# Layer-0 opening in five uneven column groups, with the shift sums moved to TensorE

## The diff under test

The 16 tiles are grouped as 3, 4, 4, 3 and 2, and the slices of `ada_w` and `w_in` are laid out for that. The shift sums become row matmuls on TensorE, like the scale sums: the condition is spread with zeros between its copies (`CZ`), so that scale sums land in even rows and shift sums in odd rows of the same accumulator, and `columns` reads both with one matmul per tile. `shift` on VectorE is gone. The order of loads and of work on all engines in the opening is new; the bias pieces all run in the first two groups. Further on, `rotate` and some `ada` units change places. `steps`, `keep_bias`, `rooted` and `lo` do what they did.

```diff
+GROUPS = ((0, 3), (3, 4), (7, 4), (11, 3), (14, 2))
+LAST = len(GROUPS) - 1
+def row_tiles(n): return 8 if n == 2 else 4
...
     c[:, C_BLK:C_BLK + 4] = i[:, None] // 32 == np.arange(4)[None, :]
-    c[:, C_LEAD] = i % 32 == 0
+    c[:, C_LEAD:C_LEAD + 2] = i[:, None] % 32 == np.arange(2)[None, :]
...
-        for g in range(4):
-            scale_unit(g, 0)
-            if g:
-                weight_unit(2, g - 1)
-            scale_unit(g, 1)
-            scale_unit(g, 2)
+        for g, (_, n) in enumerate(GROUPS):
+            count = KT // row_tiles(n)
+            for i in range(count - 1):
+                scale_unit(g, i)
             weight_unit(0, g)
+            scale_unit(g, count - 1)
             weight_unit(1, g)
-            scale_unit(g, 3)
-        weight_unit(2, 3)
...
-        for n, count in enumerate((0, 1, 1, 1, 2, 1, 1, 2)):
+        for n, count in enumerate((1, 1, 1, 2, 1, 2, 1, 1)):
...
-            n = 4 * g + i
+            n, u = m.shift_at(g, i), m.scales[g][i]
             if n >= RING:
-                wait("shift_step", ("used", n - RING))
-            sp.dma_start(m.PRO[:, n % RING, :], t["ada_open"][SH1, g, i]).then_inc(m.pro_full[n % RING], 16)
+                wait("shift_used", n - RING)
+            sp.dma_start(m.PRO[:, n % RING, 0:u.nk * u.cols], t[f"ada_open{g}"][SH1, i]).then_inc(m.pro_full[n % RING], 16)
...
         def row_kept(g):
-            wait("row_used", ("row", g))
-            m["row_kept"].tick(A(m.ROWS, m.PS[:, 6, :], ACT.Copy), g)
+            n = P * GROUPS[g][1]
+            wait("shift_used", m.shift_at(g, len(m.scales[g]) - 1))
+            m["row_kept"].tick(A(m.ROWS[:, 0:n], m.PS[:, 6, 0:n], ACT.Copy), g)
...
 
         c0, c1, c2 = m.even_in[:3]
-        for g in range(4):
+        for g in range(LAST + 1):
             if g:
                 hi(c2.w[g - 1])
             hi(c0.w[g])
-            hi(c1.w[g])
             row_kept(g)
             opened(g)
-        hi(c2.w[3])
+            hi(c1.w[g])
+        hi(c2.w[LAST])
...
-        def scale_rows(g, i):
-
-            u = m.scales[4 * g + i]
+        def cond_rows(k, src, odd, start, stop):
+
+            return mm(m.PS[32 * (k % 4):32 * (k % 4) + 32, 6, 0:src.shape[-1]], m.CZ[:, k, odd:odd + 32], src, start=start, stop=stop)
+
+        def mod_rows(g, i):
+
+            u, n = m.scales[g][i], m.shift_at(g, i)
             pe.wait_ge(m.raw_full[u.s % RING], 16 * (u.s // RING + 1))
             if g and i == 0:
                 wait("row_kept", g - 1)
...
+            pe.wait_ge(m.pro_full[n % RING], 16 * (n // RING + 1))
+            for k in range(u.nk):
+                ins = cond_rows(u.kt + k, m.PRO[:, n % RING, u.cols * k:u.cols * k + u.cols], 1, False, u.kt + k >= KT - 4)
+            m["shift_used"].tick(ins, n)
 
         def columns(g):
 
             wait("row_kept", g)
...
+            if g < 2:
+                wait("bias_kept", (2, 5)[g])
+            both = m.PS[:, 7, 0:2 * KT].rearrange("p (s k) -> p s k", k=KT)
+            at, n = GROUPS[g]
+            for j in range(n):
+                ins = mm(both[:, :, at + j], m.ROWS[:, P * j:P * j + P], m.CON[:, C_LEAD:C_LEAD + 2], start=True, stop=True)
             m["columns"].tick(ins, g)
 
         c0, c1, c2 = m.even_in[:3]
...
+        bias_piece(0)
+        wait("cond_spaced", 0)
+        mod_rows(0, 0)
+        bias_piece(1)
+        x_raw(0)
+        x_raw(1)
+        mod_rows(0, 1)
+        spread_both()
+        bias_piece(2)
+        mod_rows(0, 2)
+        x_raw(2)
+        x_raw(3)
+        mod_rows(0, 3)
+        columns(0)
+        for g in range(1, LAST):
+            four = GROUPS[g - 1][1] == 4
+            opening_unit(c0, g - 1)
+            mod_rows(g, 0)
+            if g == 1:
+                bias_piece(3)
+            opening_unit(c1, g - 1, (0, 1))
+            mod_rows(g, 1)
+            if g == 1:
+                bias_piece(4)
+            opening_unit(c1, g - 1, (2, 3) if four else (2,))
+            mod_rows(g, 2)
+            if g == 1:
+                bias_piece(5)
+            if four:
+                opening_unit(c2, g - 1, (0,))
+            mod_rows(g, 3)
+            opening_unit(c2, g - 1, (1,) if four else (0,))
             columns(g)
+            opening_unit(c2, g - 1, (2, 3) if four else (1, 2))
+        opening_unit(c0, LAST - 1)
+        mod_rows(LAST, 0)
+        opening_unit(c1, LAST - 1)
+        mod_rows(LAST, 1)
+        opening_unit(c2, LAST - 1, (0,))
+        columns(LAST)
+        opening_unit(c2, LAST - 1, (1, 2))
         for c in (c0, c1, c2):
-            opening_unit(c, 3)
+            opening_unit(c, LAST)
...
-        out_unit(1, 2, 1)
-        values(11)
+        out_unit(1, 2, 1, lambda: values(11))
...
-        def shift(g, i):
...
+        def spaced():
+
+            link(V.memset(m.CZ, 0.0))
+            wait("silu_done", "cond")
+            m["cond_spaced"].tick(V.tensor_copy(m.CZ[:, :, 0:34:2], m.COND[:].unsqueeze(2).to_broadcast([P, KT, 17])), 0)
...
-        wait("silu_done", "cond")
-        shift(0, 0)
         steps(0)
-        shift(0, 1)
+        spaced()
+        steps(1)
+        keep_bias(0)
+        steps(2)
         inverse_root(("norm", 0), 2, D)
         for tb in range(2):
             ins = TS(m.DG[:, tb, :], m.ID, m.RS[:, 3, tb:tb + 1], None, ALU.mult)
         m["diag_ready"].tick(ins, 0)
-        shift(0, 2)
+        keep_bias(1)
         wait("spread_done", 0)
         link(V.tensor_copy(m.RSP, m.PS[:, 5, 0:T]))
         rooted(0)
         rooted(1)
-        lo(m.even_in[0].w[0])
-        shift(0, 3)
+        c0, c1, c2 = m.even_in[:3]
+        keep_bias(2)
+        lo(c0.w[0])
         rooted(2)
         rooted(3)
-        lo(m.even_in[1].w[0])
         opened(0)
-        steps(1)
-        c0, c1, c2 = m.even_in[:3]
-        for g in range(1, 4):
-            shift(g, 0)
+        lo(c1.w[0])
+        for g in range(1, LAST + 1):
+            if g == 1:
+                steps(3)
             lo(c2.w[g - 1])
-            shift(g, 1)
-            keep_bias(2 * g - 2)
-            if g < 3:
-                steps(2 * g)
-            shift(g, 2)
+            if g == 1:
+                keep_bias(3)
+                steps(4)
+                steps(5)
+                keep_bias(4)
             lo(c0.w[g])
-            keep_bias(2 * g - 1)
-            if g < 3:
-                steps(2 * g + 1)
-            shift(g, 3)
+            if g == 1:
+                keep_bias(5)
+            opened(g)
             lo(c1.w[g])
-            opened(g)
-        lo(c2.w[3])
+        lo(c2.w[LAST])
...
         lo(mla[5])
+        rotate()
         cmp_add(0)
-        rotate()
         lo(mla[6])
+        ada(mla_ada[5][0])
         cmp_add(1)
-        for u in mla_ada[5]:
-            ada(u)
+        ada(mla_ada[5][1])
...
```

More of the change, by code:

```diff
@@ L44, with row_tiles @@
 C_ID, C_UT, C_ONE, C_NEG, C_THR, C_INV, C_CM, C_CN = 0, 128, 256, 384, 512, 513, 545, 575
-C_BLK, C_LEAD, C_STACK, C_GROUP = 605, 609, 610, 642
-C_ALL = 646
+C_BLK, C_LEAD, C_STACK, C_GROUP = 605, 609, 611, 643
+C_ALL = 647
+GROUPS = ((0, 3), (3, 4), (7, 4), (11, 3), (14, 2))
+LAST = len(GROUPS) - 1
+def row_tiles(n):
+    return 8 if n == 2 else 4
 V_C, V_MIX, V_FFN, V_QN, V_KVN, V_FQ, V_FK, V_PK = 0, 16, 48, 80, 84, 88, 89, 90
@@ L109, in up @@
         return np.stack([tiled(w[layer], quads, 512).transpose(1, 0, 2, 3).reshape(4, -1, 2048) for layer in range(2)])
+    opening = {}
+    for g, (at, n) in enumerate(GROUPS):
+        opening[f"ada_open{g}"] = np.stack([tiled(a["ada_w"][0], [D * seg + P * at], P * n, row_tiles(n))[0] for seg in (SH1, SC1)])
+        opening[f"even_open{g}"] = tiled(even[P * at:P * at + P * n], range(0, 1536, 512), 512, n)[:, 0]
     return {
-        "even_in": tiled(even, [512 * i + 24 * (i > 4) for i in range(7)], 512), "even_gates": tiled(gates, [0], 88, KT)[0, 0],
+        **opening, "even_in": tiled(even, [512 * i + 24 * (i > 4) for i in range(3, 7)], 512), "even_gates": tiled(gates, [0], 88, KT)[0, 0],
         "even_out": tiled(a["even_w_out"][0], wide, 512),
@@ L116, in laid_out @@
         "fox_out": tiled(a["fox_w_out"][0], wide, 512),
-        "ffn_1": up(a["ffn_w1"]), "ffn_3": up(a["ffn_w3"]), "ffn_2": np.stack([tiled(a["ffn_w2"][layer], wide, 512) for layer in range(2)]),
-        "ada_open": np.stack([tiled(a["ada_w"][0], range(D * seg, D * seg + D, 512), 512) for seg in (SH1, SC1)])}
+        "ffn_1": up(a["ffn_w1"]), "ffn_3": up(a["ffn_w3"]), "ffn_2": np.stack([tiled(a["ffn_w2"][layer], wide, 512) for layer in range(2)])}
 class Unit:
@@ L383, in rows @@
             return [(w[k], per, n, per * k) for k in range(w.shape[0])]
-        self.prologue, self.scales = [], []
+        self.prologue, self.scales = [], [[] for _ in GROUPS]
         opening = [[], [], []]
         def scale_unit(g, i):
-            self.scales.append(plan.unit("r", vec=(0, SC1), kt=4 * i, kt0=512 * g))
-            self.prologue += [self.scales[-1], ("shift", g, i)]
+            n = GROUPS[g][1]
```

(126 more changed lines are left out.)

8 lines of the change are left out of this document (3 added, 5 removed).

## The computation

```python
cond = silu(c)                                     # (1, 2048)
mod = cond @ ada_w[0] + ada_b[0]                   # (1, 6 * 2048)
sh1, sc1, g1, sh2, sc2, g2 = split(mod, 6)
h = rmsnorm(x, norm_mix[0]) * (1.0 + sc1) + sh1    # (256, 2048)
p = h @ w_in                                       # w_in (2048, 3672)
# p feeds native sparse attention and latent attention (with rope);
# then x = x + g1 * (concat(o_nsa, o_mla) @ w_out)
```

## The kernel as it stood

| what | before |
|---|---|
| median of 3 runs | 2502.98 us (2500.63 to 2506.07) |
| profiled execution, its own time | 2503.7 us |
| span of that execution | 2501.9 us |
| mean granted TensorE clock | 0.985 |
| busy: TensorE, VectorE, ScalarE | 2421.1, 1701.3, 1029.8 us |
| the same as shares of the span | 97%, 68%, 41% |
| DMA, mean over the span | 255 GB/s |
| DMA, mean over the first 150 us | 350 GB/s |

### Profiler output for the unedited kernel

One profiled execution on the slowest core, in us unless ns is written; L12 is line 12 of the kernel. 1 busy time (PEld: TensorE's weight loads), 2 busy tenths in 40 slices (PEclk: granted clock), 3 DMA queues, 4 the chain that ended last, 5 costly groups with the idle time before them and its releaser, 6 DMA issues.

```text
span 2501.9 us, 29147 instructions
## 1 busy us (share of the span) xinstructions
PE 2421.1 (97%) x11664; PEld 1985.2 (79%) x11664; DVE 1701.3 (68%) x1352; ACT 1029.8 (41%) x981; POOL 13.4 (1%) x29
## 2 busy tenths in 40 slices
PE   5899799999999999999999999999999999999998
PEld 3678688778878887888888888888788888888886
DVE  6878977886776667666767666677766554445446
ACT  2234435443433333343545444545433333433334
POOL 0000000000000000000000000000000000000000
PEclk8899989999999999999999999999999999999999
DMA  9879866867886878778746555788678655555553
GB/s 372 354 278 357 314 255 237 309 234 253 313 321 236 304 253 314 257 271 310 252 162 240 214 207 208 277 310 303 230 266 309 222 194 184 187 193 191 186 193 125
DMA packets 89413, 637.68 MB, mean 255 GB/s; under 512 B 10192, under 2 KB 11088, under 8 KB 12640
## 3 DMA queue, kind: packets, MB, share of 16 engines
q1 hardware_dynamic: 87376, 627.35, 68.7%
q0 software_dynamic: 1360, 6.33, 0.7%
q10 hardware_dynamic: 576, 2.59, 0.3%
HBM read 634.10 MB, written 2.13 MB: 254 GB/s over the span
## 4 chain that ended last, share of the span: by engine, by line
PE 84%; DVE 8%; DMA 3%; issue 3%; ACT 2%; SPq 0%; DVEq 0%; ACTq 0%
PE PS L1175 25%; PE PS L1177 25%; PE PS L1176 25%; DVE WLO L1923 2%; DVE ACC L1936 1%; ACT WHI L693 1%; DMA PRO<-in_ada_open 1%; DVE ACC L2042 1%; PE PS L1253 1%; PE PS L1760 1%; DMA RAW<-in_ada_open 1%; PE PS L1344 1%; PE PS L1345 1%; PE PS L1346 0%; PE PS L1805 0%
## 5 line engine op out<-in xcount | busy, mean ns | idle before, releaser
L1175 PE MATMUL PS<-WHI,AHI 128*128 128x512 f32 x2024 | 794.9, 393 | 3.5 <-DVE WLO L1923 1.5
L1177 PE MATMUL PS<-WHI,ALO 128*128 128x512 f32 x2024 | 788.4, 390 | 0.0
L1176 PE MATMUL PS<-WLO,AHI 128*128 128x512 f32 x2024 | 787.6, 389 | 0.0
L1923 DVE TENSOR_TENSOR WLO<-RAW,WHI 128x2048 fp32r<-128x2048 f32 (+2 forms) x217 | 492.2, 2268 | 313.1 <-ACT WHI L693 313.0
L693 ACT ACTIVATE WHI<-RAW 128x2048 fp32r<-128x2048 f32 (+2 forms) x217 | 411.9, 1898 | 671.9 <-PE PS L1177 503.4
L2525 DVE TENSOR_TENSOR WLO<-RAW,WHI 128x2048 fp32r<-128x2048 f32 x174 | 398.8, 2292 | 351.0 <-ACT WHI L1016 351.0
L1016 ACT ACTIVATE WHI<-RAW 128x2048 fp32r<-128x2048 f32 x174 | 333.7, 1918 | 577.8 <-PE PS L1177 559.8
L1175 PEld LDWEIGHTS PS<-WHI,AHI 128*128 128x128 f32 x2024 | 380.1, 188 | 85.4 <-DVE WLO L2525 3.8
L1177 PEld LDWEIGHTS PS<-WHI,ALO 128*128 128x128 f32 x2024 | 379.9, 188 | 79.7
L1176 PEld LDWEIGHTS PS<-WLO,AHI 128*128 128x128 f32 x2024 | 380.3, 188 | 76.6
L1175 PE MATMUL PS<-WHI,GHI 128*128 128x512 f32 x864 | 340.6, 394 | 5.6 <-DVE WLO L1923 4.7
(11 more groups left out here) (341 smaller groups left out, 1720.3 us busy)
## 6 DMA issues: line engine op xcount, KB each, us to landing
RAW<-in_ffn SPq DMA_DIRECT2D x264, 1024.0 KB, 5.0
RAW<-in_ada_w SPq DMA_DIRECT2D x160, 1024.0 KB, 5.3
RAW<-in_fox_in SPq DMA_DIRECT2D x64, 1024.0 KB, 5.0
RAW<-in_even_in SPq DMA_DIRECT2D x28, 1024.0 KB, 7.2
RAW<-in_ada_open SPq DMA_DIRECT2D x16, 1024.0 KB, 8.9
PRO<-in_ada_open SPq DMA_DIRECT2D x16, 1024.0 KB, 11.1
RAW<-in_even_out SPq DMA_DIRECT2D x16, 1024.0 KB, 7.0
RAW<-in_fox_out SPq DMA_DIRECT2D x16, 1024.0 KB, 6.0
```

Of the source, the lines that this page charges most:

```text
L1175: mm(dst(tb), xh, whi[:, k, :], start=first and k == 0, stop=False)
L1176: mm(dst(tb), xh, wlo[:, k, :], start=False, stop=False)
L1177: ins = mm(dst(tb), xl, whi[:, k, :], start=False, stop=last and k == nk - 1)
L1923: TT(m.w_view(m.WLO, u), m.w_view(m.RAW, u), m.w_view(m.WHI, u).bitcast(F32), ALU.subtract).then_inc(m["lo_ready"].sem, 1)
```

## On the chip

Faster: a run takes 0.77% less time than it did.

The changed kernel took 2484.66 us (median of 4 runs, 2483.92 to 2485.39), beside 2504.22 us before (4 runs): a ratio of 0.9923, 95% interval 0.9911 to 0.9935, or 19.6 us faster. The forecast was 2483.

A forecast was written before the change was run, and what follows sets the result against it. The prediction took the opening to be held by its loads and the order of work around them, with VectorE's shift sums freeing slots late. Sum: 2503 - 19 (opening) - 1 (moved units) = 2483 us, range 2472 to 2493.

The forecast's parts named there:

- The cause in the opening: Opening: VectorE's 45 us of shift sums free load slots late; the change takes them off VectorE.
- the landing of the opening's last byte: Opening before the change: the last byte could land near 118 us at 422 GB/s, but landed at 133.5.
- The opening's term: Opening: claimed to end near 140 us instead of near 159.5, 19 us gained.
- The re-placed work: Moved rotation and adaLN units: can shorten waits such as the 5.0 us load at 366 us; counted 1 us.
- an earlier start with three tiles: First group of the opening: its first product starts near 33 us instead of 45.4.
- 36 matmuls instead of 72 behind the last columns: End of the opening: the last group leaves 36 matmuls instead of 72 behind its columns.
- up to 22 us of TensorE: Opening: shift sums as row matmuls add up to 22 us on TensorE; joined column matmuls give back a few.
- The slower side: Opening: TensorE stalls at each group and stays at half clock, ending near 170 us, kernel 2513 us; chance 0.04.

## Looking back

### Why the total was right, and two of its terms were not

**The cause in the opening held, its path only in part.** The forecast said that VectorE's 45 us of shift sums free the load slots late and so hold the opening, and that taking them off lets it run closer to the loads. With three of four of these multiply-adds left out of the old kernel, order and groups unchanged, the opening ended at 149.0 us instead of 158.8. That is the main cause: 9.8 of the 15.0 us that the opening gave. The path was in part another. In the old kernel TensorE waited for no load from 40 us to the end of the opening: it waited 4.8 us for the shift sums themselves, 6.4 for the low parts of the modulated tiles and 4.7 for the copied rows; with the sums thinned out the first of these waits was gone and the others were 4.6 and 4.7. The chain of waits of the old kernel shows how a group border then looked (start, duration, what):

```profile
103.59 0.67 DVE ACC L2042
104.28 0.76 DVE ACC L2042
105.06 0.76 DVE ACC L2042
105.85 0.76 DVE ACC L2042
106.66 1.87 PE PS L1426 x8
108.53 1.86 PE PS L1410 x8
110.45 0.77 PE PS L1344
111.22 0.43 PE PS L1345
```

Four multiply-adds end a group, TensorE waits for them, and afterwards its column and row matmuls and the first products run at half clock. Only in the last group does the chain pass through a load. Its issue waited for a slot that a weight's low part on VectorE freed, and sums follow it:

```profile
119.83 2.30 DVE WLO L1923
122.15 0.33 SPq L569
122.52 1.22 SPq L565
123.78 9.70 DMA PRO<-in_ada_open
133.51 0.76 DVE ACC L2042
```

The forecast took 133.5 us for the landing of the opening's last byte; it is that of the last shift load, and one weight of the opening was issued behind it, at 126.7 us. A border in the changed kernel looks like this:

```profile
83.93 1.06 PE PS L1422 x8
84.99 0.43 PE PS L1361
85.65 0.24 PE PS L1363
...
86.57 0.79 PE PS L1446 x8
87.36 0.34 PE PS L1361
```

The column matmuls are half as many (one for scale and shift), no VectorE sum stands before them, and the products between run at 0.23 to 0.24 us. The changed kernel's chain now passes through four shift loads of 8.2 to 10.6 us between 45.7 and 127.9 us: in that sense the opening did move towards its loads.

**The opening's term was too large: 19 us forecast, 15.0 measured.** The forecast had it end near 140 us instead of 159.5. The first product came at 35.3 us (33 forecast, 45.4 in the old kernel), so 10.1 of the 15.0 us were won before it; the last product of the opening ended at about 142, and the next began only at 143.8. From the first product to the end of the last it took 107 us, as forecast. The 4 us that are missing lie at both ends: the start 2 us late, and 1.8 us of wait for the next weight's low part:

```profile
PE PS L1191 <- DVE WLO L1963: 1.8, 1, 1.8
```

**What was lost behind the opening was not in the sum.** The lead of 15.0 us was 11.7 at the first attention scores; in two kernels with the same code up to there it fell from 14.7 to 12.4 and from 14.6 to 13.3, so the loss is 1 to 3 us. TensorE was 36.9 us busy over the 40 us from 183.8 on, against 39.1 in the old kernel's matching stretch (198.8 to 238.8); the waits named are for low parts of weights. With four even groups the lead was still 14.6 (first scores at 246.4 us), but by 350 us that kernel is within 0.5 us of the changed one. Why was not tried.

**The re-placed work was mis-sized: 1 us forecast, 4 measured where it lies and 7 to 8 in the whole time.** With only the rotation and the order of the output stage (its adaLN units and one attention step) put back, the kernel took 2492.25 us against 2484.66. Its first product of the first FFN started 4.2 us later and its last up-projection product 8.4 later; the second 4 us arose between 1297 and 1320 us, where no code differs and the loads ran at 37 GB/s for 10 us instead of 247. A kernel with the new places and fewer shift loads lost 1.9 us there as well, so that this too comes of the places is not shown. The forecast named the right place, the 5.0 us load at 366 us that had to wait for its slot, but supposed that other waits would take the gain back. In the old kernel's chain the rotation (L2347 to L2351), a split and an addition come first, and then the sum that frees the slot of that load:

```profile
357.75 0.69 DVE S L2347
...
360.60 0.79 DVE WLO L1923
361.38 1.33 issue
362.72 1.21 DVE O L2335
363.92 2.27 DVE ACC L1936
```

In the changed kernel the rotation is over earlier and the first sum stands before the second addition:

```profile
347.30 2.20 DVE WLO L1963
349.50 2.26 DVE ACC L1976
```

That sum is 14.4 us earlier than before, while the compressed branch around it is 9.6 us earlier. With the places put back it starts at 350.7 us, 1.2 later than in the changed kernel, although the branch around it is 2.1 us earlier (349.1 against 351.2).

TensorE's waits from 340 to 500 us (line, for whom: us in total, times, longest) show two that are gone, of 2.2 us for `O` and of 1.2 us for `X`; both were there again when the places alone were put back. They are 3.4 us together, but the wait of `L1706` for a weight is new in the changed kernel, so over this stretch the waits named differ by some 2 us between the two places (7.1 against 5.2 us in all); the rest of the 4.2 us is not laid out. Before:

```profile
PE PS L1175 <- DVE WLO L1923: 4.8, 5, 1.6
PE PS L1653 <- DVE O L2272: 2.2, 1, 2.2
PE PS L1271 <- DVE X L2417: 1.2, 1, 1.2
```

After:

```profile
PE PS L1191 <- DVE WLO L1963: 1.5, 2, 1.2
PE PS L1706 <- DVE WLO L1963: 1.3, 1, 1.3
```

The two errors are nearly equal and opposite. With both places put back the kernel was 12.5 us faster than the old one on the same chip, where the forecast had 19 for the opening; the other 7 of the 19.6 us came, by the whole times, with the places, where it had 1. That is why the total of 2483 came so close to 2484.66, and it is luck.

**The uneven groups bring nothing that can be measured.** The forecast counted on an earlier start with three tiles and on 36 matmuls instead of 72 behind the last columns. With even groups of four, all else new, the kernel took 2480.35 us, a ratio to the old kernel of 0.9904 (0.9888 to 0.9921) against 0.9923 (0.9911 to 0.9935) with uneven ones. The first product did come 3.3 us later and the opening ended 1.0 us later, yet the last up-projection products of the two start within 0.1 us. The early start was real; from the first product to the first one behind the opening the uneven groups then took 108.5 us and the even ones 106.2.

**The shift sums on TensorE cost nothing that the runs can show.** The forecast charged up to 22 us of TensorE for them and called the opening nearly full. The rows of both kinds took 37.1 us instead of 22.3, so 14.8 more, as most ran at the full clock. But with about half of the shift rows' TensorE time left out (9.7 us instead of 18.3) the opening ended 4.8 us later, not earlier, at a mean granted clock of 0.91 instead of 1.00 (over 40 to 140 us), and TensorE waited 9.4 us for loads instead of 4.5. The whole time, 2487.00 us or a ratio of 0.9939 (0.9922 to 0.9957), cannot be told from the changed kernel's. And with ten of eighteen shift loads cut away the opening ended only 4.8 us earlier. The reading that fits both is that loads and TensorE are nearly matched, so that time taken off one turns up as a wait for the other, and that work on TensorE while it would otherwise wait for a load kept its clock up. The Trainium skill's page "TensorE: Matmul & The Clock Gate" (section "What's actually happening") says that the array's clock is gated by how busy it has lately been, between 1.2 and 2.4 GHz; the granted 0.50 after the wait at 80 to 84 us and the steady 1.00 in the fuller kernel agree.

**The slower side did not come.** It needed half clock throughout the opening; from 40 to 140 us the clock was 1.00. Its price was also too low by its own terms: 288 products at 0.43 us are 124 us, row sums at twice 24 are 48, and 8 for bias and columns make 180, which from 33 us on ends near 213 us and not at 170, so the kernel near 2556 us and not at 2513.

What stays open: some 4 us between the old kernel with a quarter of its shift sums (149.0) and the new opening with even groups (144.8). Nearly all of it lies before the first product, at 42.4 us in the one and 38.6 in the other; from there to the first product behind the opening they take 106.6 and 106.2 us. The order of loads and of work before the first product is new, and it was not run alone. In the old kernel the chain to the first product passes through a shift load of 16.3 us and four shift sums, in the changed kernel through the load of `x` (13.7 us) and the norm behind it. The new opening with its shift sums on VectorE was not run either.

### What to carry to other kernels

When sums on a side engine hold up the engine that does the products, move them to that engine, if it has idle time: here 60 multiply-adds of 0.75 us on VectorE became row matmuls that filled TensorE's waits. Do not credit a change of group sizes, or of any shape, before it has been run alone: it looked like the point of this change and was worth nothing that could be measured. Count the places where one long VectorE block stands before the sums that free a load slot; moving such work gave 4 us where it lies and 7 to 8 in the whole time, beside 15 for the whole new opening. And check a total that comes true term by term: this one did so by two errors of opposite sign.

### What the runs showed of the hardware

With work taken away from TensorE the opening ended later in the profiled execution (148.6 us instead of 143.8, with 8.6 us less of shift rows). Two waits for loads, of 1.80 and 1.41 us with 1.07 us of row sums between them, were followed by a granted clock of 0.50: eight row matmuls took 1.94 us instead of 1.06, and products came every 0.43 us instead of every 0.23. At the same border with the shift sums in place TensorE was 2.40 us busy of the 4 us from 80 to 84, not 1.55, and the clock stayed at 1.00.

Row sums are cheap on TensorE: four float32 sums of 512 columns (eight instructions, median 616 ns each in the old kernel) took 0.99 us together at the full clock, 0.12 us for each instruction, while full-width products of 512 columns came every 0.23 us, so the strips of the array worked side by side; the same four sums took VectorE 3.0 us (4 times 0.75). The Trainium skill's page "TensorEngine Tiling (Array Packing)", section "When to Use Tiling", gives fourfold column tiling for a left side of 32 columns, which is the shape here, and the trace agrees.
